# Banded attention with stationary values in two column halves and reciprocals spread by a matmul

**Trace summary.** The page is one execution under the profiler, slowest core; times in us unless marked ns, Lnnn a source line. Parts: engine busy times, 40 slices in busy tenths (PEclk is TensorE's granted clock), DMA queues, the critical chain, the costliest instruction groups (busy, mean ns, idle before and its releaser), DMA issues. The chain is left out here.

```text
span 1773.1 us, 25768 instructions
## 1 busy us (share of the span) xinstructions
PE 1735.4 (98%) x9180; PEld 1478.7 (83%) x9180; DVE 1222.1 (69%) x1720; ACT 803.9 (45%) x1577; POOL 767.4 (43%) x494
## 2 busy tenths in 40 slices
PE   8999999999998999999999999899999999999998
PEld 6997888888887999899988878778888888888887
DVE  3628688879948999688833366875666566575767
ACT  3435333435637888656510145633333333344453
POOL 1407577767533898520022232465555555400000
PEclk9999999999999999999999999999999999999999
DMA  8233233435767665412034242233223323385734
GB/s 349 86 109 137 96 119 155 164 133 190 262 181 199 170 146 146 142 33 72 1 143 160 90 166 87 80 109 117 95 98 126 119 95 128 115 281 201 257 105 178
DMA packets 98567, 249.86 MB, mean 141 GB/s; under 512 B 12321, under 2 KB 26017, under 8 KB 98338
## 3 DMA queue, kind: packets, MB, share of 16 engines
q1 hardware_dynamic: 98466, 248.52, 41.9%
HBM read 183.07 MB, written 65.41 MB: 140 GB/s over the span
## 5 line engine op out<-in xcount | busy, mean ns | idle before, releaser
L750 POOL TENSOR_TENSOR ring<-raw_w,ring 128x512 fp32r<-128x512 f32 x120 | 186.8, 1574 | 138.4 <-ACT ring L621 138.3
L78 PE MATMUL psum<-h_hi,ring 128*128 128x512 f32 x400 | 155.8, 390 | 3.0 <-ACT z L667 2.0
L80 PE MATMUL psum<-h_hi,ring 128*128 128x512 f32 x400 | 155.6, 389 | 0.0
L79 PE MATMUL psum<-h_lo,ring 128*128 128x512 f32 x400 | 155.6, 389 | 0.0
L78 PE MATMUL psum<-u_slot 128*128 128x512 f32 x308 | 120.4, 391 | 1.0 <-DVE u_slot L2953 0.8
L80 PE MATMUL psum<-u_slot 128*128 128x512 f32 x308 | 120.2, 390 | 0.0
L79 PE MATMUL psum<-u_slot 128*128 128x512 f32 x308 | 119.9, 389 | 0.0
L621 ACT ACTIVATE ring<-raw_w 128x512 fp32r<-128x512 f32 x120 | 72.5, 626 | 100.5 <-DVE raw_w L915 32.0
L1406 DVE TENSOR_REDUCE mx<-psum 128x1 f32<-128x1280 f32 x64 | 95.1, 1486 | 9.2 <-PE psum L1292 8.8
L1339 ACT ACTIVATE e<-psum,neg_m 128x1280 f32<-128x1280 f32 x64 | 85.0, 1328 | 31.2 <-DVE neg_m L1407 31.2
L2552 POOL TENSOR_TENSOR cut_lo<-i_raw,cut_hi 128x512 fp32r<-128x512 f32 x44 | 66.8, 1519 | 59.3 <-ACT cut_hi L2407 59.3
(11 more groups left out here) (413 smaller groups left out, 5219.9 us busy)
## 6 DMA issues: line engine op xcount, KB each, us to landing
raw_w<-in_w_pairs SPq DMA_DIRECT2D x40, 512.0 KB, 4.5
qk_dram<-room SPq DMA_DIRECT2D x26, 512.0 KB, 3.6
room<-in_w_ada SPq DMA_DIRECT2D x24, 512.0 KB, 5.3
gates_dram<-ost SPq DMA_DIRECT2D x24, 512.0 KB, 3.0
b_g<-gates_dram SPq DMA_DIRECT2D x8, 1536.0 KB, 7.6
stage<-in_w_ff SPq DMA_DIRECT2D x22, 512.0 KB, 5.9
i_raw<-in_w_ff SPq DMA_DIRECT2D x22, 512.0 KB, 4.9
f_dram<-h SPq DMA_DIRECT2D x22, 512.0 KB, 3.3
```

Source lines behind the costliest of these rows:

```text
L78: pe.matmul(out, sh, mh, start=first, stop=False, skip_group_check=onto)
L79: pe.matmul(out, sh, ml, start=False, stop=False, skip_group_check=onto)
L80: return pe.matmul(out, sl, mh, start=False, stop=last, skip_group_check=onto)
L750: pool.tensor_tensor(w_lo[i], source(p, i), w_hi[i].bitcast(F32), ALU.subtract).then_inc(w_lo_ready, 1)
```

**Timings so far.**

- time, median of 3: 1775.76 us (1774.87 to 1776.3)
- span of the profiled execution: 1773.1 us
- TensorE matmuls, busy: 1735.4 us (98%)
- VectorE, busy: 1222.1 us (69%)
- ScalarE, busy: 803.9 us (45%)
- GpSimd, busy: 767.4 us (43%)
- value products (line 1657), records: 608, from 732.7 to about 899 us

**Reference program.**

```python
def sink_softmax(s, sink):
    sk = sink.astype(jnp.float32)[:, :, None, None]
    m = jnp.maximum(jnp.max(s, axis=-1, keepdims=True), sk)
    e = jnp.exp(s - m)
    return e / (jnp.sum(e, axis=-1, keepdims=True) + jnp.exp(sk - m))

def window_sink_attention(q, k, v, kc, vc, sink):
    ...
        s_band = jnp.where(ok, s_band, -jnp.inf)
        s_ctx = jnp.einsum('bqkgd,bjkd->bkgqj', qblk, kc).astype(jnp.float32) * scale
        p = sink_softmax(jnp.concatenate([s_band, s_ctx], axis=-1), sink_g)
        vv = jnp.concatenate([vb, vc], axis=1)
        return jnp.einsum('bkgqj,bjkd->bqkgd', p.astype(v.dtype), vv)
```

**Patch.** The product of a unit is turned round: the values of one tile (128 keys x 64) are stationary, the turned exponentials stream, and the two heads write partitions 0 to 63 and 64 to 127 of one bank. The result is then already transposed, and the output transpose is gone. Each reciprocal, which stood in a column, is spread over 64 partitions by a matmul with a broadcast stationary and the identity as moving tile (`spread`); ScalarE copies that to SBUF (`over_copy`) and VectorE multiplies. A group of turned squares is now a run of four across both heads, so VectorE's copy of a group is one instruction. From unit 9 on GpSimd forms the sink terms and the low part of the output. Reciprocals are taken a step later, ScalarE's order and the places of the next stage's first products are changed.

```diff
-        o = [sb(f"wo{b}", [P, 2, HD]) for b in range(2)]
+        y_full = [sb(f"wy{b}", [P, P]) for b in range(2)]
...
+        def weights_at(u):
+
+            return pt[u % 2][:].rearrange("p s k n -> p (s k) n")
+
+        def group(u, part):
+
+            return weights_at(u)[:, 4 * part:4 * part + len(squares(u)[part]), :]
...
-            if 0 <= i - 3 < UN:
-                ring["out", i - 3, 0] = len(ring)
+                ring["rec", i - 1, 0] = len(ring)
...
             def turn(u):
-                for s in range(2):
-                    pe.wait_ge(exp_done[s], u + 2)
                 for part, todo in enumerate(squares(u)):
                     b, bank = use("turn", u, part)
+                    for s in sorted({s for s, _ in todo}):
+                        pe.wait_ge(exp_done[s], u + 2)
                     for n, (s, k) in enumerate(todo):
                         mm = pe.transpose(bank[:, n * P:(n + 1) * P], e[u % 2][s][:, k * P:(k + 1) * P], ident[:])
                     mm.then_inc(turned[b], 1)
...
-                tiles = tiles_of(u)
+                tiles, out = tiles_of(u), bank[:, 0:P]
+                for n, k in enumerate(tiles):
+                    for s in range(2):
+                        mm = pe.matmul(out[s * HD:(s + 1) * HD, :], val[kv][:, k, :], weights_at(u)[:, s * len(tiles) + n, :],
+                                       start=(n == 0), stop=(n == len(tiles) - 1))
+                mm.then_inc(turned[b], 1)
+
+            def spread(u):
+                pe.wait_ge(rec_ready, u + 1)
+                b, bank = use("rec", u)
                 for s in range(2):
-                    for n, k in enumerate(tiles):
-                        mm = pe.matmul(bank[:, s * HD:(s + 1) * HD], pt[u % 2][:, s, n, :], val[kv][:, k, :], start=(n == 0),
-                                       stop=(n == len(tiles) - 1))
+                    mm = pe.matmul(bank[s * HD:(s + 1) * HD, 0:P], rec[:, u % 4, s:s + 1].to_broadcast([P, HD]), ident[:],
+                                   start=True, stop=True)
                 mm.then_inc(turned[b], 1)
-
-            def out(u):
-                pe.wait_ge(o_ready, u + 1)
-                b, bank = use("out", u)
-                pe.transpose(bank[:, 0:P], o[u % 2][:].rearrange("p s d -> p (s d)"), ident[:]).then_inc(turned[b], 1)
...
                 if i == UN + 1:
+                    first["product"](pe, 0, range(2, BC))
+                if 0 <= i - 2 < UN:
+                    products(i - 2)
+                if i == UN:
                     for s in range(2):
                         pe.wait_ge(exp_done[s], UN + 1)
                     pe.wait_ge(*final("da", GROUPS - 1))
-                    first["product"](pe, 0)
-                if i == UN + 2:
-                    pe.wait_ge(*final("pool", GROUPS - 1))
-                    first["product"](pe, 1, range(2))
-                if 0 <= i - 2 < UN:
-                    products(i - 2)
+                    first["product"](pe, 0, range(2))
                 if 0 <= i - 1 < UN:
                     turn(i - 1)
-                if 0 <= i - 3 < UN:
-                    out(i - 3)
+                    spread(i - 1)
                 if i in POOL_STEPS:
                     pool_product(POOL_STEPS.index(i))
                 for n in range(4):
...
-            def copy_out(u):
-                b, used = slot("turn", u, 0)
+            def copy_out(u, part):
+                b, used = slot("turn", u, part)
                 act.wait_ge(turned[b], used + 1)
-                act.activation(pt[u % 2][:, 0, 0:4, :], banks[4 + b].rearrange("p (k n) -> p k n", n=P), ACT.Copy)\
+                out = group(u, part)
+                act.activation(out, banks[4 + b][:, 0:len(squares(u)[part]) * P].rearrange("p (k n) -> p k n", n=P), ACT.Copy)\
                    .then_inc(free[b], 1)
+
+            def over_copy(u):
+                b, used = slot("rec", u)
+                if u == 0:
+                    act.wait_ge(*att["squares"])
+                if u >= 2:
+                    act.wait_ge(yc_lo_ready, u - 1)
+                act.wait_ge(turned[b], used + 1)
+                act.activation(y_full[u % 2][:], banks[4 + b][:, 0:P], ACT.Copy).then_inc(free[b], 1)
 
             def output_hi(u):
                 kv, blk, pair = at(u)
-                b, used = slot("out", u)
-                act.wait_ge(turned[b], used + 1)
-                act.activation(y_hi[2][:, kv * 2 + pair, blk * P:(blk + 1) * P], banks[4 + b][:, 0:P], ACT.Copy).then_inc(yc_hi_ready, 1)
+                act.wait_ge(*final("av", u))
+                act.activation(y_hi[2][:, kv * 2 + pair, blk * P:(blk + 1) * P], y_full[u % 2][:], ACT.Copy).then_inc(yc_hi_ready, 1)
...
+                if 0 <= i - 2 < UN:
+                    over_copy(i - 2)
                 if i < UN:
                     exp(i, 0)
                     exp(i, 1)
...
                     drain["act"](drain["steps"][2])
                     act.wait_ge(*att["last_out"])
                     act.sem_inc(free[2], 1)
-                if UN - 2 <= i <= UN:
-                    if i == UN - 2:
-                        act.wait_ge(pooled_ready, GROUPS)
-                    first["act"](act, i - UN + 2)
-                if 0 <= i - 1 < UN:
-                    copy_out(i - 1)
                 if i < UN:
                     sinks(i)
-                if 0 <= i - 3 < UN:
-                    output_hi(i - 3)
+                if 0 <= i - 1 < UN:
+                    copy_out(i - 1, 0)
+                if 0 <= i - 2 < UN:
+                    output_hi(i - 2)
+                if UN - 3 <= i < UN:
+                    if i == UN - 3:
+                        act.wait_ge(pooled_ready, GROUPS)
+                    first["act"](act, i - UN + 3)
...
+            normed(0)
+            normed(1)
+            for u in range(POOL_FROM, UN):
+                sinks(pool, u)
+                if u - 3 >= POOL_FROM:
+                    output_lo(pool, u - 3)
+                g, rest = divmod(u - 4, 3)
+                if rest == 0 and 2 <= g < GROUPS:
+                    normed(g)
+                if u == UN - 2:
+                    first["pool"](pool, 0)
+            output_lo(pool, UN - 3)
+            first["pool"](pool, 1)
+            for u in (UN - 2, LAST):
+                output_lo(pool, u)
+            first["pool"](pool, 2)
...
                 ch.link(v.tensor_tensor(sums[:, u % 2, :], sums[:, u % 2, :], es[:, u % 2, :], ALU.add))
-                ch.link(v.reciprocal(rec[:, u % 4, :], sums[:, u % 2, :]))
+                v.reciprocal(rec[:, u % 4, :], sums[:, u % 2, :]).then_inc(rec_ready, 1)
+
+            def copy_out(u, part):
+                b, used = slot("turn", u, part)
+                v.wait_ge(turned[b], used + 1)
+                v.tensor_copy(group(u, part), banks[4 + b][:, 0:len(squares(u)[part]) * P].rearrange("p (k n) -> p k n", n=P)).then_inc(free[b], 1)
 
             def output(u):
                 b, used = slot("av", u)
-                v.wait_ge(turned[b], used + 1)
                 if u == 0:
                     for done in ("last_out", "squares"):
                         v.wait_ge(*att[done])
-                v.tensor_tensor(o[u % 2][:], banks[4 + b][:, 0:P].rearrange("p (s d) -> p s d", s=2),
-                                rec[:, u % 4, :].unsqueeze(2).to_broadcast([P, 2, HD]), ALU.mult).then_inc(o_ready, 1)
-                v.wait_ge(o_ready, u + 1)
-                v.sem_inc(free[b], 1)
-
-            def copy_out(u, part):
-                b, used = slot("turn", u, part)
                 v.wait_ge(turned[b], used + 1)
-                for n0, s, k0, cnt in split_runs(squares(u)[part]):
-                    ins = v.tensor_copy(pt[u % 2][:, s, k0:k0 + cnt, :],
-                                        banks[4 + b][:, n0 * P:(n0 + cnt) * P].rearrange("p (k n) -> p k n", n=P))
-                ins.then_inc(free[b], 1)
-
-            def output_lo(u):
-                kv, blk, pair = at(u)
-                b, used = slot("out", u)
-                v.wait_ge(yc_hi_ready, u + 1)
-                here = (slice(None), kv * 2 + pair, slice(blk * P, (blk + 1) * P))
-                v.tensor_tensor(y_lo[2][here], banks[4 + b][:, 0:P], y_hi[2][here].bitcast(F32), ALU.subtract).then_inc(free[b], 1)
+                v.wait_ge(*final("rec", u))
+                v.tensor_tensor(y_full[u % 2][:], banks[4 + b][:, 0:P], y_full[u % 2][:], ALU.mult).then_inc(free[b], 1)
...
                     maximum(ch, i, 0)
+                if 0 <= i - 1 < UN:
+                    reciprocals(ch, i - 1)
+                if i < UN:
                     maximum(ch, i, 1)
-                    sinks(i)
+                    if i < POOL_FROM:
+                        sinks(v, i)
                 if i == 3:
                     v.wait_ge(*att["squares"])
                     v.tensor_scalar(ss[:], ss[:], 1.0 / DA_V, EPS, ALU.mult, ALU.add).then_inc(ss_ready, 1)
...
```

(41 more changed lines are left out.)

**Effect.** New time over old: 1.0014, so close to no change.

The changed kernel took 1778.03 us, the median of 20 runs (1774.99 to 1781.48), against 1775.38 us of the kernel before (20 runs, 1773.73 to 1779.32). The ratio is 1.0014 with a 95% interval of 1.0008 to 1.0021: a little slower, where 1752 us was forecast. The time lies inside the forecast range of 1740 to 1784 us, but on the other side of the kernel before. The profiled execution took 1775.55 us, at the short end of the 20, so the page (span 1773.8 us against 1773.1) shows less than the loss of the median.

A forecast was written before the change was run, and what follows sets the result against it. TensorE was taken to bound the banded attention; products save 33 us, the spread adds 7, dropped transposes save 3.5, leaving about 29, less 5 for side costs: 1775.8 - 24 is about 1752 us, range 1740 to 1784.

The forecast's parts named there:

- a saving of about 29 us on TensorE: Banded attention: products save 33 us, the spread adds 7 us, 32 removed transposes take away 3.5 us.
- The way to a loss that the forecast named: Halves run in turn, products keep 66 us, spread costs 14 against 3.5: about 1786 us; slower by over 0.2%: chance 0.18.
- That TensorE set the pace: Banded attention, about 735 to 892 us: TensorE busy 24.9 and 25.0 of 25 us, VectorE 20.3 to 21.0.
- The bet that the two halves run at once: Value products, 608 records, 66 us: alternating halves occupy different array columns and run together, saving 33 us; no row showed it.
- comes close to the period: With TensorE a microsecond shorter per unit, VectorE's maximum, copy and product nearly fill it; shares a 5 us deduction.
- may cost: Switching TensorE between half and whole tiles may take time; shares the 5 us deduction with VectorE's chain.
- The price of the spread: Spreading the reciprocals by matmul adds 128 records on TensorE, 7 us at half price.
- VectorE's copy of 1.08 us in three pieces: Read as the third copy; becomes one piece of 0.69 us, but shortens nothing by itself.

**Why the prediction was wrong.**

The forecast was 1752 us: a saving of about 29 us on TensorE, cut by 5 us for all that might follow from it. The measured time is 1778.03 us, the ratio 1.0014 (1.0008 to 1.0021), a loss of some 2.7 us. The way to a loss that the forecast named, the two column halves running one after the other, did not come about; another did.

**That TensorE set the pace was right for the kernel before.** In the changed kernel it no longer does: with the products of one head issued after all those of the other, the products of a unit took 0.71 us longer, and a unit only 0.30 us. (A unit is a block of 128 queries with two heads; there are 32.)

**The bet that the two halves run at once was right.** The forecast said that no row showed it. Alternating products into the two column halves do run side by side: 20 records take 1.31 us instead of 2.34, and between 775 and 885 us the mean step from the first product to the first transpose fell from 2.10 to 1.20 us. That is 0.90 us a unit, about 29 us over 32 units, against the 33 us forecast for the products. The Trainium skill, "TensorE: Matmul & The Clock Gate", in the table of its section "Why this matters for your kernels", says that small outputs in distinct column groups run concurrently; here they do, and issued head after head they hardly do (1.95 us to the next transposes instead of 1.24).

**The step that failed is what the forecast let follow from the saving: that VectorE's chain "comes close to the period" and that changes between half and whole tiles "may cost", with 5 us taken off for both.** Each of the two costs more than that. The table has the mean time in us from the start of one group of TensorE's work to the start of the next, in the nine units from 21 to 29, read from the traces and rounded:

| | before | changed | sums and reciprocal back at the end of their step | heads one after the other |
|---|---|---|---|---|
| scores | 1.46 | 1.56 | 1.56 | 1.56 |
| products | 2.18 | 1.24 | 1.24 | 1.95 |
| transposes | 1.10 | 1.45 | 1.28 | 1.24 |
| output transpose, or spread | 0.20 | 0.57 | 0.49 | 0.37 |
| work of the other branches | 0.40 | 0.40 | 0.40 | 0.40 |
| unit | 5.33 | 5.22 | 4.96 | 5.52 |

In the last column TensorE waits for no other engine, so its 1.24 and 0.37 are what transposes and spread take by themselves. Of the 0.94 us that the products save in these units, 0.41 go to TensorE's own longer groups (0.10 in the scores, 0.14 in the transposes, 0.17 in the spread), 0.41 to waits (1.45 for 1.24, 0.57 for 0.37), and 0.11 are left. Over 32 units that is some 13 us for each of the two, by estimate; with the 5.1 us lost in units 5 to 8 (below) it uses up the 29 us and about 2 us more.

**The waits are VectorE's chain: it does not come close to the period, it becomes it.** This is the main cause of the outcome: 10.8 of the 26 us that are missing came back when it was shortened. In two units of three the last transposes wait for a bank that VectorE gives back only after the first maximum, the sums and the reciprocal, and the second maximum; spread and next scores start after those transposes in every unit of the traces. In the kernel before, VectorE's low part had ended some 0.4 us before these transposes began, in units of five tiles; with 0.9 us off TensorE that lead was gone. The waits in the spread's row are for ScalarE's copy of the first group, which stands behind the exponentials that need the second maximum. And this very change put the softmax's sums and their reciprocal between the maxima; I had read them as moved, and not asked what they then stand in front of. With only these two put back at the end of their own step the kernel took 1767.22 us, a ratio of 0.9955 (0.9939 to 0.9972): 10.8 us less than the changed kernel, a unit 4.96 us, and the waits of the transposes for VectorE's low parts fell from 4.0 us to 0.3 between 775 and 885 us. The opposite confirms it: with the reciprocal made 0.78 us longer in its new place, a unit took 0.66 us longer and the kernel 1791.8 us.

**The price of the spread was right for its own records, and too low for its changes of tile shape.** Its four records start in two pairs, 0.15 us apart (0.44 us in all, where one transpose took 0.27), so two run at once, as the forecast had it. But each unit now changes four times between half and whole tiles, and the trace has an idle of some 0.17 us before the first weight load of a new shape. With the spread done in one full-width matmul, two of those changes fewer, the stretch from the transposes to the next scores was 1.44 us instead of 1.67: 0.23 us a unit, so some 7 us over the stage for these two alone. The Trainium skill, "TensorEngine Tiling (Array Packing)", section "Tiling Modes", says that a change of tiling mode drains TensorE; the trace agrees.

**A loss that the forecast did not have at all:** in units 5 to 8 the stage takes 5.1 us longer than before (27.47 us against 22.39). There GpSimd works on rows of 1024, and VectorE's sums, now earlier, come up against it: 1.45 us instead of 0.15, ending 0.02 us after GpSimd's operation. With the sums and the reciprocal back in their place the stretch takes 22.68 us. After two waits of about 2.3 us TensorE's granted clock also fell to the lower of its levels, 1.2 GHz, for part of the stretch (0.74 of full speed over 765 to 770 us, where the products of a unit took 2.17 us instead of 1.24). The kernel before, and the one with the sums put back, kept 2.4 GHz there; the window of the kernel before, with the granted clock of 1.00 behind the engines' busy times:

```profile
765.00:770.00 5.00, 5.00 (x40) 4.87 (x40) 4.65 (x13) 2.75 (x7) 1.46 (x2) 1.00 0.00 0
```

**One reading was wrong, but no term of the sum hung on it.** The forecast read VectorE's copy of 1.08 us in three pieces as the third group of transposes; the row covers two groups, and the two single copies of after take 1.01 us. The copy was expected to become 0.39 us shorter, and became 0.07 us shorter.

What stays open: the waits that are left with the sums put back (4.96 us a unit, where TensorE's own groups add up to 4.81) were not taken apart. And in the traces the program is 2.2 us shorter after the first scores of unit 31, where the change moved the next stage's first products; no experiment touched that.

**What to carry to other kernels.**

When a change takes time off a full engine, write down the chain through the other engines for one period, in their program order, before counting the saving: here VectorE's two maxima and one returned bank were some 0.4 us away from holding TensorE up, and the change took 0.9 us off TensorE. A small operation that is moved is priced by what stands behind it in its new place, not by its length: 0.3 us between the two maxima cost 10.8 us, nearly half of it in units 5 to 8, where GpSimd was busy at that moment.

**What the runs showed of the hardware.**

- Matmuls of 32-bit floats with 64 stationary columns, alternating between the two column halves, start in pairs, 0.109 us from pair to pair, so 0.055 us a record; with one head after the other, the same 20 take 1.95 us to the next group, 0.09 to 0.10 us a record.
- A change between whole tiles and tiles of 64 stationary columns left TensorE's weight loads idle for some 0.17 us; two changes fewer shortened a unit's stretch by 0.23 us.
- VectorE's reciprocal of 128 columns took 0.95 us and of 2 columns 0.17 us, 6 ns for each further column, while its copy of 512 columns from PSUM took 0.69 us.
- A VectorE addition of 128x2 with both inputs in SBUF took 1.45 us beside a GpSimd operation on 128x1024, and ended 0.02 us after it.
